# A decoder layer on eight cores: w_out's first blocks loaded into X, and the mixer's filling work reordered

## What was changed

- The four blocks of w_out that pass 0 needs first get slots 12 to 15, which lie in X: the first two once all sums are taken, the next two once all maps are multiplied. All six ring slots in RG that project_out can use are then left to the blocks behind them.
- Pass 0's kv units go 12 to steps 8 to 15 and 20 to steps 16 to 23 (16 and 16 before); pool unit 7 moves from step 21 to 20. In the last step the gates' product comes ahead of kv 30 and 31.
- Pass 1's pool units are spread over all steps (before: steps 4 to 7). In the last step gates come ahead of gate unit 7 and map 3.
- VectorE takes the pool sums of step s-1 between the convolution of step s and the scan of step s-1 (before: the sums of step s, behind that scan).
- The last tile of the last LayerNorm is done by VectorE alone (with ScalarE's rstd), in halves; before, ScalarE, VectorE and GpSimd each did a part.

```diff
-for _s, _lo, _hi in [(8 + _i, 2 * _i, 2 * _i + 2) for _i in range(8)] + [(16, 16, 18), (17, 18, 19), (18, 19, 21), (19, 21, 22),
-                     (20, 22, 24), (21, 24, 26), (22, 26, 29), (23, 29, 32)]:
+for _s, _lo, _hi in ((8, 0, 2), (9, 2, 3), (10, 3, 5), (11, 5, 6), (12, 6, 8), (13, 8, 9), (14, 9, 11), (15, 11, 12), (16, 12, 14),
+                     (17, 14, 16), (18, 16, 19), (19, 19, 21), (20, 21, 24), (21, 24, 27), (22, 27, 30), (23, 30, 32)):
     FILL0[_s] = kvs(_lo, _hi)
-for _s, _c in ((16, 0), (17, 1), (17, 2), (18, 3), (19, 4), (19, 5), (20, 6), (21, 7)):
+for _s, _c in ((16, 0), (16, 1), (17, 2), (18, 3), (19, 4), (19, 5), (20, 6), (20, 7)):
     FILL0[_s].append(("pool", _c))
...
-FILL1 = {0: [("gate", 2)], 1: [("gate", 3)], 2: [("gate", 4), ("gate", 5)], 3: [("gate", 6), ("gate", 7)],
-         4: [("pool", 0), ("pool", 1)], 5: [("pool", 2), ("map", 0), ("pool", 3)],
-         6: [("pool", 4), ("map", 1), ("pool", 5)], 7: [("pool", 6), ("map", 2), ("pool", 7), ("map", 3)]}
+FILL1 = {0: [("gate", 1), ("pool", 0)], 1: [("gate", 2), ("pool", 1)], 2: [("pool", 2), ("pool", 3)],
+         3: [("gate", 3), ("pool", 4), ("map", 0)], 4: [("gate", 4), ("pool", 5), ("map", 1)], 5: [("gate", 5), ("pool", 6)],
+         6: [("pool", 7), ("map", 2)], 7: [("gate", 6), ("gate", 7), ("map", 3)]}
+
+LAST_FIRST = (0, 1)
...
-    order = [("proj", 0)] if p == 0 else [("proj", 24), ("gate", 0), ("gate", 1)]
+    order = [("proj", 0)] if p == 0 else [("proj", 24), ("gate", 0)]
...
-        order += (FILL0, FILL1)[p][s]
-        order.append(("gates", G0[p] + s))
+        fill = (FILL0, FILL1)[p][s]
+        n = LAST_FIRST[p] if s == NSTEP[p] - 1 else len(fill)
+        order += fill[:n] + [("gates", G0[p] + s)] + fill[n:]
...
-            return RG[:, 4096 * s:4096 * (s + 1)] if s < 8 else H[:, 4096 * (s - 8):4096 * (s - 7)]
+            home, first = (RG, 0) if s < 8 else (H, 8) if s < 12 else (X, 12)
+            return home[:, 4096 * (s - first):4096 * (s - first + 1)]
...
+            if name[:2] == ("out", 0) and name[2] < 2:
+                SLOT[name] = (14, 15, 12, 13)[2 * name[2] + name[3]]
+                BEFORE[name] = ("sums", "maps")[name[2]]
+                continue
...
                     conv(G0[p] + s)
+                    for u in (FILL0, FILL1)[p][s - 1] if s else []:
+                        if u[0] == "pool":
+                            sums(p, u[1])
                     if s >= 1 and (p, s) != (0, 8):
                         scan(G0[p] + s - 1)
-                    for u in (FILL0, FILL1)[p][s]:
-                        if u[0] == "pool":
-                            sums(p, u[1])
...
+                if (li, p, t) == (2, 1, 7):
+                    for h in range(2):
+                        x = xft(t)[:, h * 1024:(h + 1) * 1024]
+                        stt(x, x, rs[:, t:t + 1], gb[1][:, h * 1024:(h + 1) * 1024], ALU.mult, ALU.add).then_inc(
+                            *v_n.up(li, p, t, h))
+                    return
...
-                if before == "D":
+                if before == "sums":
+                    e.wait_ge(*v_mix.at(0, 7))
+                elif before == "maps":
+                    e.wait_ge(*m_pool.at(0, 7))
+                elif before == "D":
```

More of the change, by code:

```diff
@@ L272, in build_nc @@
         g_n = sig("g_n")
-        d_ring = {i: sig(f"d_ring{i}") for i in (0, 1, 2, 3, 4, 5, 8, 9)}
+        d_ring = {i: sig(f"d_ring{i}") for i in (0, 1, 2, 3, 4, 5, 8, 9, 12, 13, 14, 15)}
         d_xt = [sig(f"d_xt{i}") for i in range(8)]
@@ L934, in scalar_program @@
                 else:
-                    for t in range(8):
+                    for t in range(7):
                         last_scale(t)
+                    rstd(2, p, 7)
         def vector_program(e):
@@ L1165, in vector_program @@
                                 normalise(2, p, t)
+                            elif cb == 3 and t < 7:
+                                last_mean(t)
                             elif cb == 3:
-                                last_mean(t)
-                if p == 1:
-                    last_gain(7)
+                                normalise(2, p, t)
         def gpsimd_program(e):
@@ L1295, in sync_program @@
                     for h in range(2):
-                        e.wait_ge(*g_n.at(t, h))
+                        if t < 7:
+                            e.wait_ge(*g_n.at(t, h))
+                        else:
+                            e.wait_ge(*v_n.at(2, p, t, h))
                         e.dma_start(out=rows[:, h * 1024:(h + 1) * 1024],
```

## What the kernel has to compute

```python
def hybrid_mixer(x, ...):
    proj = x @ w_in                       # D=2048 -> pool 1024 | lru 1024 | gate 1024
    y_pool = multiscale_pool(u_pool, w_pool, b_pool, pool_scale)   # trailing means over 2/4/8/16, minus token, 4 maps
    h = rg_lru(causal_depthwise_conv(u_lru, conv_w, conv_b), w_a, b_a, w_x, b_x, lam)  # h = a*h + b along the sequence
    y_lru = h * jax.nn.gelu(u_gate)
    return jnp.concatenate([y_pool, y_lru], axis=-1) @ w_out
...
y = hybrid_mixer(x, ...);                 x = layer_norm(ALPHA * x + y, ln1_g, ln1_b)
y = memory_cross_attention(x, mem, ...);  x = layer_norm(ALPHA * x + y, ln2_g, ln2_b)
y = squared_relu_mlp(x, w1, w2);          x = layer_norm(ALPHA * x + y, ln3_g, ln3_b)
```

## The kernel as it stood

| | us |
|---|---|
| time, median of 3 (lowest to highest) | 3187.2 (2983.6 to 3248.4) |
| the profiled execution's own time | 2987.3 |
| span of its slowest core | 2985.8 |
| spans of the eight cores | 2972.3 to 2985.8, granted clock 0.981 or 0.982 on each |
| TensorE (PE) busy | 2837.4 (95%) |
| VectorE (DVE) busy | 1074.2 (36%) |
| ScalarE (ACT) busy | 795.3 (27%) |
| GpSimd (POOL) busy | 174.1 (6%) |
| chain that ended last | PE 83%, DMA 10%, DVE 4%, issue 2%, ACT 1% |

### Profiler output for the unedited kernel

The page is one execution under the profiler, slowest core; times in us unless marked ns, Lnnn a source line. Parts: engine busy times, 40 slices in busy tenths (PEclk is TensorE's granted clock), DMA queues, the critical chain, the costliest instruction groups (busy, mean ns, idle before and its releaser), DMA issues.

```text
span 2985.8 us, 34274 instructions; the slowest of 8 cores (2972.3 to 2985.8 us)
## 1 busy us (share of the span) xinstructions
PE 2837.4 (95%) x13504; PEld 1316.2 (44%) x13504; DVE 1074.2 (36%) x1334; ACT 795.3 (27%) x990; POOL 174.1 (6%) x264
## 2 busy tenths in 40 slices
PE   5898996999999999999999997999999999999997
PEld 1355553444444444444444443444444444444443
DVE  3656575387402001001017666578211011011025
ACT  3666655032320210210210453031410210210203
POOL 1000000000000000000000000000000000000005
PEclk9999998999999999999999998999999999999998
DMA  9899979756744434434455844467644434434432
GB/s 142 135 155 170 161 133 154 221 127 129 139 87 85 85 57 85 85 61 80 86 94 146 156 72 132 119 149 143 131 73 83 76 68 85 83 59 88 81 57 113
DMA packets 130733, 327.42 MB, mean 110 GB/s; under 512 B 89488, under 2 KB 89744, under 8 KB 95760
## 3 DMA queue, kind: packets, MB, share of 16 engines
q0 software_dynamic: 35136, 249.64, 47.2%
q1 hardware_dynamic: 95440, 75.59, 8.9%
HBM read 511.92 MB, written 25.17 MB: 180 GB/s over the span
## 4 chain that ended last, share of the span: by engine, by line
PE 83%; DMA 10%; DVE 4%; issue 2%; ACT 1%; POOLq 0%; DVEq 0%; POOL 0%; SPq 0%; ACTq 0%
PE pd L609 35%; PE pd L688 30%; PE pd L453 12%; DMA RG<-wall 8%; PE pd L665 3%; PE pd L633 2%; DVE A L941 2%; DMA X<-B 1%; PE pd L499 1%; DVE A L944 1%; DMA RG<-xk 1%; PE pd L517 0%; DMA H<-wall 0%; PE pd L512 0%; DVE st L1077 0%
## 5 line engine op out<-in xcount | busy, mean ns | idle before, releaser
L609 PE MATMUL pd<-RG,H 128*128 128x512 bf16 x5376 | 1167.8, 380 | 18.1 <-DVE A L941 11.2
L688 PE MATMUL pd<-X,RG 128*128 128x512 bf16 x4096 | 885.4, 379 | 0.7 <-DMA X<-B 0.7
L609 PEld LDWEIGHTS pd<-RG,H 128*128 128x128 bf16 x5376 | 526.7, 98 | 657.3 <-issue 26.9
L688 PEld LDWEIGHTS pd<-X,RG 128*128 128x128 bf16 x4096 | 400.6, 98 | 484.3 <-issue 1.7
L944 DVE TENSOR_TENSOR A<-A,pd 128x512 f32<-128x512 f32 x192 | 131.7, 686 | 1094.5 <-PE pd L609 1094.4
L745 ACT ACTIVATE pd<-pd 128x1024 f32<-128x1024 f32 (+1 forms) x152 | 132.8, 874 | 1237.7 <-PE pd L688 1237.7
L941 DVE SCALAR_TENSOR_TENSOR A<-A,pd 128x512 f32<-128x512 f32 x192 | 130.5, 680 | 422.3 <-PE pd L609 372.5
L453 PE MATMUL pd<-X,RG 128*128 128x512 bf16 x1024 | 228.3, 384 | 18.3 <-DMA RG<-wall 18.3
L1181 POOL DMA_DIRECT2D RG<-wall x196 | 104.3, 532 | 2373.8 <-PE pd L609 1014.6
L453 PEld LDWEIGHTS pd<-X,RG 128*128 128x128 bf16 x1024 | 101.0, 99 | 143.5 <-issue 25.9
L745 ACT ACTIVATE H<-pd 128x1024 bf16<-128x1024 f32 (+1 forms) x168 | 151.5, 902 | 47.4 <-PE pd L453 33.3
(11 more groups left out here) (92 smaller groups left out, 1310.0 us busy)
## 6 DMA issues: line engine op xcount, KB each, us to landing
RG<-wall POOLq DMA_DIRECT2D x192, 1024.0 KB, 9.9
A<-xtok SPq DMA_DIRECT2D x16, 1024.0 KB, 13.2
RG<-lnp SPq DMA_DIRECT2D x12, 1024.0 KB, 8.3
H<-wall POOLq DMA_DIRECT2D x11, 1024.0 KB, 18.6
X<-xpk POOLq DMA_DIRECT2D x8, 1024.0 KB, 15.6
RG<-m_s POOLq DMA_DIRECT2D x8, 1024.0 KB, 9.0
RG<-v_s POOLq DMA_DIRECT2D x8, 1024.0 KB, 7.9
out_tok<-A SPq DMA_DIRECT2D x8, 1024.0 KB, 5.6
```

Of the source, the lines that this page charges most:

```text
L609: ins = e.matmul(bank(b), lhsT=lhs(n), rhs=w[:, k * 512:(k + 1) * 512], start=(n == 0), stop=(n == nk_each * len(blocks) - 1))
L688: ins = e.matmul(bank(b), lhsT=s[:, k * 256 + o:k * 256 + o + 128], rhs=Xv[:, k, half * 512:(half + 1) * 512], start=(k == 0), stop=(k == ...
```

## A guess before measuring

TensorE was taken to bound the kernel, with the change acting where it stands still: 19 + 10 + 3.5 + 2 = 34.5 us off 2987.3 us profiled and 2983.6 us lowest timed, so 2950 us, range 2928 to 2972.

## Timing with the edit

The kernel now needs 1.2% less time.

| | before | after |
|---|---|---|
| time, median (lowest to highest) | 3087.4 us (2983.6 to 3248.4), 4 runs | 2950.2 us (2950.0 to 2950.6), 4 runs |
| the profiled execution's own time | 2987.3 | 2950.4 |
| span of its slowest core | 2985.8 | 2948.8 |
| TensorE busy | 2837.4 (95%) | 2835.1 (96%) |
| ScalarE's table loads | 76 | 79 |

The kernel became 1.2% faster: ratio 0.9883, 95% interval [0.9869, 0.9896]. The median of before holds runs in which the cores of one die ran at a lower granted clock; every ratio leaves such runs out, and in the last two experiments, where cores 0 to 3 did so in every run, only cores 4 to 7 are read.

A forecast was written before the change was run, and what follows sets the result against it.

The forecast's parts named there:

- the one on the gates: Last step of each pass: gates ahead take the last scan off pass 0's end; gate unit 7 covers them in pass 1.
- Pass 0's mixer: End of pass 0's mixer: transfers set the start, only DMA time unused earlier can be won; 10 of 29 us, between 0 and 22.
- The step's other half: End of pass 0's mixer: gates ahead of kv 30 and 31 take the last scan off the end; no separate size.
- Freed slots save 3.5 us: L609: free slots for w_out's later blocks save one of two waits, 3.5 us; pass 1's stays.
- Pass 1's mixer, 19 us: End of pass 1's mixer: 17 us of map 3's wait for VectorE goes, plus 2 us of low-clock loss after it.
- gate unit 7 covers the gates' way through ScalarE: End of pass 1's mixer: gate unit 7 hides the gates' ScalarE work, part of the reasoning for taking away 17 us.
- The tail, 2 us: Last tile: dropping hops between engines, of which GpSimd's addition alone is 1.04 us, saves 2 us.
- The way to the other side: Steps 16 to 23: four more kv blocks make TensorE wait mid-way, eating both mixers' gains; about 2995 us, no separate chance.

The follow-up runs named there:

- the last two experiments: Changed kernel with the last step's gates behind gate unit 7 and map 3 in pass 1, or behind kv 30 and 31 in pass 0: means 2939.2 and 2942.2 us.

## Review

### Why the prediction was right in the total and wrong in its terms

The prediction gave 2950 us (2928 to 2972) and within 2% with 92%; measured were 2950.2 us and 1.2% less. But its terms were off, and the total came out by their cancelling, which is luck. The step that failed is the one on the gates: in the last step of each pass their product was put ahead of filling units, which was to take the last scan off the end of pass 0's mixer and, with gate unit 7 as cover, to cost nothing in pass 1. It gained nothing in pass 0 and cost 4.6 us in the stage behind, and it cost 5.9 us in pass 1.

**The main cause** is that the new lists of filling units, with the pool sums taken earlier, take TensorE's waits out of the mixers of both passes. Pass 1's part (pool units spread, sums taken early) is worth 15 us: with all of it put back, the gates' place too, the kernel took 2965.2 us in place of 2950.2. Pass 0's part (four kv units moved from steps 8 to 15 behind step 16, pool unit 7 one step earlier) is worth 13 us: with that list and the gates' place put back the kernel took 2963 to 2964 us, and the first product of pass 0's output projection went back to 516.6 us from 498.3 on the mean over the cores (519.0 before). The last tile on VectorE is worth 7.5 us (put back: 2957.7 us). Together 15 + 13 + 7.5 = 35.5 us, against 33 to 37 us between the kernels' single runs: nothing large is left over.

**Pass 0's mixer: mechanism right, size wrong.** The step said that transfers set the start and only DMA time left unused earlier can be won, 10 of 29 us of waits. The start moved by 20.5 us (20.7 on the mean over the cores). The DMA share between 440 and 480 us rose from 0.65 to 0.95 and falls back to 0.62 with the old list. What was missed: TensorE also stood between 200 and 300 us, where two kv units a step ask for more transfers than they give TensorE work, and that wait (8.6 us, now 1.0) was no part of the sum. The profile's busy tenths had shown it as an 8 in TensorE's fourth slice. How much of the 20.5 us comes from there and how much from the fuller DMA engines no run separates. The step's other half, that gates ahead of kv 30 and 31 take the last scan off the end, was wrong: putting them behind left the start where it was (501.2 against 501.4 us on the same chip), and made the stage behind it 4.6 us shorter (113.7 against 118.3 us). With the gates ahead ScalarE gets to kv's last results later, so their last store and the loads of x behind it are issued 8.1 us later (493.4 against 485.2), and TensorE waits for VectorE, which waits for x.

**Freed slots save 3.5 us: wrong.** The wait for w_out's later blocks (0.2 to 4.6 us before, by core) did go in pass 0, and TensorE waited 4.1 to 4.6 us for VectorE in its place, on all eight cores: VectorE waited for tiles of x that share the same full DMA engines, and whose loads took 24 to 26 us from issue to landing, against 14 to 17 us with the four blocks back in the ring. With them back the cores' mean was 2941.6 to 2943.6 us, against 2943.1 to 2944.3. A wait for one transfer, removed in a stretch where the DMA share is 1.0, came up at the next one. It needs both, X and the gates ahead: with X and the gates behind kv 30 and 31 TensorE waited 0 to 1.4 us for VectorE there.

**Pass 1's mixer, 19 us: the failing step was that gate unit 7 covers the gates' way through ScalarE.** The 17.3 us wait for the pooled values went as forecast, but the wait ahead of the output projection, 3.3 to 4.0 us before, became 8.9 us, equal on all eight cores. ScalarE takes its work in the list's order, so gates moved ahead on TensorE moved ahead on ScalarE too: map 3's eviction, which the projection waits for, now stands behind two tanh, two exp, a square root, a GeLU and table loads. With the gates put behind gate unit 7 and map 3 the wait was 3.0 us. So the stretch gained 14.3 us, of which 2 or so are the products behind the 17.3 us wait, which ran slowly (mean granted clock 0.80 from 1800 to 1845 us), and the "gates ahead" part of the change costs 5.9 us at this place. With the gates last the stretch from pass 0's MLP to pass 1's projection took 1066.7 to 1066.8 us, 20.2 us less than the 1087.0 before: the 19 us were there, and the gates' move gave a third of them back. What gained is that the pooled values are ready in time; whether the spread units or the earlier sums do that, no run separates.

Each table load in that queue took 1.28 us. The Trainium skill, page "ScalarE: Activation LUTs", section "What ACT_TABLE_LOAD costs", gives about 1283 ns for one; the trace agrees.

**The tail, 2 us: 7 measured**, 904.9 us from pass 1's MLP to the end before and 897.8 to 898.2 after. The arithmetic saved 2.3 us (from the last aggregate's start to the end of the last VectorE or GpSimd instruction, 9.5 us before and 7.2 us after), as forecast. The rest is GpSimd's DRAIN at the end of the program, 12.0 us long, which ends 7.6 us after its last addition; the other engines wait for it. No term of the sum had it. With the last tile back on GpSimd, SyncE waited 4.9 us at the end, and 0.2 us without.

**The way to the other side** (four more kv units late make TensorE wait in the middle) didn't come true: between 300 and 440 us TensorE stood 1.9 us before and 1.9 us after, now for ScalarE in place of the transfers. The 2995 us given for it had no rows behind it.

### What to carry to other kernels

Where filling work needs more transfer than it gives TensorE time, spread it by the DMA share of each stretch: look for a stretch with a free share ahead of the one in which the engines are full and TensorE waits. Moving a unit ahead in a list that every engine walks moves it ahead on all of them; ask which engine's queue the next stage waits for, and what the move puts in front of that. Here it delayed an eviction at one mixer's end (5.9 us) and a store with the loads behind it at the other's (4.6 us), so the changed kernel with the gates last in both passes should be faster still; that kernel wasn't run. The engine with the slow way to the end of the program shouldn't have the last piece of work.

### What the runs showed of the hardware

GpSimd's DRAIN at the end of the program took 11.97 us in three kernels, PE's 4.08 us, SyncE's 7 to 13 ns. It starts while GpSimd's last additions still run, and ended 7.6 us after the last of them in all three (2977.9 and 2985.6 us before; 2940.9 and 2948.5 after; 2948.1 and 2955.7 with the tile put back). The Trainium skill, page "VectorE: DVE Perf Modes", section "The DRAIN you can't avoid", tells of DRAINs from the program's preamble and postamble that last about 12 ns on all five engines: SyncE's agrees, GpSimd's and PE's don't, nor do ScalarE's (0.2 to 2.4 us) and VectorE's (1.2 to 2.5 us), and here the measurement decides.
